# An encoder kernel with 512-token and 1024-token requests: for the short ones TensorE's slot is reordered to side products, product with V, transposes, scores

## What was changed

For short requests only, TensorE's slot h becomes: side products of the first list, product with V of head h-2, transposes of head h, scores of head h+2, side products of the second list. Before it was transposes, side products of the first list, scores, product with V, second list. In the table for the short requests `q_up0` and `q_up1` go from the first list to the second of their slots, 9 and 10. The orders of the other engines follow from the same tables: within slots 9 and 10 VectorE takes the two up products after the row maximum instead of before it, and otherwise every engine but TensorE keeps its order. The tables of the long requests are untouched.

```diff
-PREPARE = [{6: "q_lat |", 7: "| q_b/0", 8: "q_b/1 | q_lat^T", 9: "q_up0 |", 10: "q_up1 |", 12: "| q_a^T0", 14: "| q_a^T1"},
+PREPARE = [{6: "q_lat |", 7: "| q_b/0", 8: "q_b/1 | q_lat^T", 9: "| q_up0", 10: "| q_up1", 12: "| q_a^T0", 14: "| q_a^T1"},
            {6: "| q_lat", 7: "| q_b/0", 8: "q_b/1 | q_lat^T", 9: "q_up0 |", 10: "| q_up1", 12: "| q_a^T0", 14: "| q_a^T1"}]
...
                     for h, (before_mix, after_mix) in enumerate(slots(first, last, q == 0, r)):
-                        if short or h % 2:
-                            turn(h, i)
-
                         if short:
                             for name in before_mix:
                                 side(name, i)
+                            if h > 1 or not first:
+                                mix(h - 2, i)
+                        if short or h % 2:
+                            turn(h, i)
                         if h + 2 < 2 * HEADS:
                             scores(h + 2, i)
                         elif not last:
...
                         if not short and h % 2 == 0 and (h or not first):
-                            mix(h - 2, i)
-                        if short and (h > 1 or not first):
                             mix(h - 2, i)
                         if not short and h % 2 == 0 and (h or not first):
                             mix(h - 1, i)
```

## What the kernel has to compute

```python
mod = silu(c) @ w_ada + b_ada; shift, scale, gate = split(mod, 3)
h = rms_norm(x, g_norm) * (1 + scale) + shift
q_lat, kv_lat, k_rope, z_a, q_b, k_b, v_b, z_b = split(h @ w_in)   # 256|128|32|512|512|128|128|512
qa = rms_norm(q_lat, g_qa) @ w_uq          # 8 heads x 96, the last 32 rotated
kv = rms_norm(kv_lat, g_kva) @ w_ukv       # 8 heads x (64 keys + 64 values)
ya = softmax(qa @ ka.T * MLA_SCALE) @ va * silu(z_a)               # group A, heads 0..7
qb, kb = axial_rotate(rms_norm(q_b)), axial_rotate(rms_norm(k_b))  # 8 query heads, 2 key heads
yb = softmax(qb @ kb.T * GQA_SCALE) @ vb * silu(z_b)               # group B, heads 8..15
x = x + gate * (concat(ya, yb) @ w_out)
# two layers, then a last rms_norm
```

## The kernel as it stood

| | |
|---|---|
| profiled execution, time and span | 2154.11 us, 2152.3 us |
| TensorE busy over the span | 1924.3 us (89%) |
| VectorE, ScalarE, GpSimd busy | 72%, 51%, 40% |
| TensorE busy in 185 to 370 us (layer 0, short) | 169.81 of 185 us, granted clock 1.00 |
| TensorE busy in 1240 to 1400 us (layer 1, short) | 142.14 of 160 us, granted clock 1.00 |
| VectorE busy in the same two stretches | 127.41 and 104.55 us |
| TensorE's waits of the product with V (L1072) for `outputs` (L1551), same two | 4.2 and 7.4 us |
| TensorE's waits of L820 for the exponential (L1804), same two | 7.5 and 7.6 us |
| ScalarE's copy of transposed probabilities (L1816), mean of 256 | 591 ns |

### Its profile

How to read it: one execution, slowest core, us unless ns; L and a number is a source line. 1 busy time by engine, 2 the same in 40 slices (tenths; PEclk the granted TensorE clock), 3 DMA queues, 4 the chain that set the end, 5 groups by cost and what they waited for, 6 DMA issues and landing times.

```text
span 2152.3 us, 41193 instructions
## 1 busy us (share of the span) xinstructions
PE 1924.3 (89%) x16202; PEld 1163.6 (54%) x16202; DVE 1559.4 (72%) x2582; ACT 1096.9 (51%) x2266; POOL 853.7 (40%) x1344
## 2 busy tenths in 40 slices
PE   4889998997899999999888889889889999999987
PEld 1445554454555555555555555546466556556554
DVE  4567766486888888888756766648687777777774
ACT  1234345264755556666633644536375555555552
POOL 0653331197623331342207842329762233234220
PEclk8999999999999999999999999999999999999999
DMA  9912225362355555565565001134234443444343
GB/s 323 347 41 69 79 89 179 143 259 60 70 138 147 134 124 137 140 155 148 117 189 210 21 31 40 50 139 154 53 77 95 96 88 65 95 95 80 77 86 77
DMA packets 345237, 253.79 MB, mean 118 GB/s; under 512 B 270058, under 2 KB 296784, under 8 KB 345044
## 3 DMA queue, kind: packets, MB, share of 16 engines
q1 hardware_dynamic: 345046, 251.16, 42.3%
HBM read 142.04 MB, written 39.88 MB: 85 GB/s over the span
## 4 chain that ended last, share of the span: by engine, by line
PE 57%; DVE 17%; DMA 12%; ACT 6%; issue 3%; POOL 3%; SPq 1%; DVEq 0%; ACTq 0%; POOLq 0%
PE psum L838 21%; DMA region<-hT 9%; PE psum L829 8%; PE psum L830 8%; PE psum L831 8%; PE psum L820 7%; PE psum L1072 5%; DVE nmax L1509 3%; DVE hT L1532 2%; POOL region L1881 2%; DMA hT<-h_transposed 1%; ACT region L1804 1%; ACT hT L1810 1%; DVE region L1458 1%; ACT region L1780 1%
## 5 line engine op out<-in xcount | busy, mean ns | idle before, releaser
L1509 DVE TENSOR_REDUCE nmax<-psum 128x1 f32<-128x1024 f32 (+1 forms) x384 | 398.4, 1038 | 9.2 <-PE psum L838 7.6
L820 PE MATMUL psum<-ident,region 128*128 128x128 f32 (+2 forms) x2200 | 311.7, 280 | 88.0 <-ACT region L1804 37.6
L820 PEld LDWEIGHTS psum<-ident,region 128*128 128x128 f32 (+2 forms) x2200 | 246.3, 141 | 137.7 <-ACT region L1804 53.9
L1881 POOL TENSOR_TENSOR region<-region,rope_sb 128x64 f32<-128x64 f32 (+3 forms) x384 | 174.9, 476 | 263.4 <-DVE region L1463 253.4
L838 PE MATMUL psum<-KTa,region 96*128 96x512 f16 x960 | 241.0, 382 | 20.9 <-ACT xn L1804 14.7
L829 PE MATMUL psum<-Wq,hT 128*128 128x512 f16 (+1 forms) x640 | 226.6, 354 | 19.4 <-DVE region L1478 10.0
L1816 ACT ACTIVATE PT_next<-psum 128x512 f16<-128x512 f32 x256 | 139.7, 591 | 178.0 <-PE psum L820 177.6
L830 PE MATMUL psum<-Wq,hT 128*128 128x512 f16 (+1 forms) x640 | 226.3, 354 | 0.0
L831 PE MATMUL psum<-Wq,hT 128*128 128x512 f16 (+1 forms) x640 | 226.2, 353 | 0.0
L838 PE MATMUL psum<-KTb,region 128*128 128x512 f16 x640 | 170.2, 380 | 14.5 <-ACT xn L1804 9.1
L1525 DVE TENSOR_TENSOR PT_next<-psum,PT_next 128x512 f16<-128x512 f32 x256 | 164.1, 682 | 20.3 <-ACT PT_next L1816 20.2
(11 more groups left out here) (222 smaller groups left out, 3980.5 us busy)
## 6 DMA issues: line engine op xcount, KB each, us to landing
Wq<-w_in_parts SPq DMA_DIRECT2D x16, 896.0 KB, 6.5
hT<-h_transposed SPq DMA_DIRECT2D x24, 512.0 KB, 4.2
Va<-in_w_ada SPq DMA_DIRECT2D x12, 1024.0 KB, 5.2
h_transposed<-parts SPq DMA_DIRECT2D x20, 512.0 KB, 3.0
Wout<-in_w_out SPq DMA_DIRECT2D x4, 2048.0 KB, 12.2
Wout<-in_w_out SPq DMA_DIRECT2D x16, 512.0 KB, 4.6
w_in_parts<-parts SPq DMA_DIRECT2D x14, 512.0 KB, 2.8
parts<-in_w_in SPq DMA_DIRECT2D x14, 512.0 KB, 4.5
```

Source lines behind the costliest of these rows:

```text
L820: return nc.tensor.transpose(out, in_, ident[0:n, 0:n])
L1509: last = nc.vector.reduce_max(nmax[:, h:h + 1], scores_buf(h, S), AX_X, negate=True)
L1881: mul = lambda out, a, b: nc.gpsimd.tensor_tensor(out, a, b, ALU.mult)
```

## On the chip

The kernel now needs 1.1% more time.

With the change the kernel takes 2182.12 us, median of four runs (2179.96 to 2187.87), against 2153.82 us for four runs before it. The ratio of the timed runs is 1.0114 (95% interval 1.0082 to 1.0145), about 24.6 us slower; the two medians by themselves lie 28.3 us apart, a ratio of 1.0131, inside that interval. The profiled execution took 2183.31 us, with a span of 2181.4 us. It has the same instructions as before; the lines after the first edit carry a number one lower (L1550 is `outputs`, L1551 before).

A forecast was written before the change was run, and what follows sets the result against it. TensorE, busy about 90%, sets the pace in the short requests, so order only wins or loses its idle time. Terms 12.6 - 6.3 + 2.6 = 8.9 us slower, shaded to 8, gave 2160 us, range 2145 to 2174.

The forecast's parts named there:

- The wait before the product with V of head 0 grows: Short tile boundaries, three per layer: later `outputs` and scores of head 4 lose 2.3 us (layer 1), 1.9 (layer 0): plus 12.6.
- The third wait: Layer-1 tile, 1.24 us before the first up product: becomes 0.6 us and about 1 us before head 8's product; a draw.
- Late tanh of the gates z_a and z_b: Slots 1 and 4: z_a some 0.8 us later; z_b delays head 6's exponential 1.3 us, unhidden in two last tiles: plus 2.6.
- The side product q_lat fills the wait for the exponential of head 6: Slot 6, 1.79 us wait before the transposes: saves 1.6 us in three layer-1 tiles, 0.5 in three of layer 0: minus 6.3.
- The strongest way to the other side: Waits for exponentials, 15.1 us in two stretches, vanish; boundary loss under 1 us each: 2143 us; faster by over 0.3% given 0.2.

The follow-up runs named there:

- both repairs: Changed kernel, with products with V of heads 0 and 8 behind the scores and transposes ahead of z_a/1 and z_b/1 in slots 1 and 4: 2157.77 us, ratio 0.9981.

## Review

### Why the prediction was wrong

The prediction was 2160 us, in a range of 2145 to 2174; the kernel takes 2182.12 us (ratio 1.0114, 1.0082 to 1.0145). The direction, slower, was right, and so was the mechanism at head 0; the size was about a third of what was measured, 8 us for some 25. Two steps failed. TensorE's work behind the longer stop was priced at the full clock, where it ran at the lower one; and the wait that moved to the product with V of head 8 was taken as a draw, where the second half of the tiles lost 6.8 us.

The main cause is the new place of the product with V, ahead of the slot's transposes and scores. Those of heads 0 and 8 have to wait until VectorE has read the bank they write to. In the old order the transposes and scores of the slot were already issued when TensorE stopped there; in the new one they stand behind the stop, so VectorE, which needs these scores next, stops too. With only these two products put back behind the scores the kernel took 2171.03 us where the kernel before took 2161.14 (ratio 1.0032 instead of 1.0114): about 18 of 25 us gone. With the product with V moved alone, and nothing else of the change, it took 2203.24 us against the same 2161.14 (ratio 1.0201).

In the eight short tiles the kernel lost 22.2 us where the prediction's terms add up to 8.9: 9.5 us in layer 0 where they give 5.5, and 12.7 us in layer 1 where they give 3.4. In layer 1 TensorE's busy time grew by 8.3 us, nearly the 9.3 that are missing there; in layer 0 it grew by 0.8 only, so that miss is idle time.

Point by point. Lag is how much later the exponential of a head starts than in the kernel before; its growth from one head to the next is summed over the eight short tiles.

- **The wait before the product with V of head 0 grows, at six tile boundaries, 12.6 us.** The mechanism was right and the term undersized: at heads 3 and 4 the lag grew by 17.8 us, 6.4 in layer 0 where 5.7 had been counted and 11.3 in layer 1 where it was 6.9. One wait in layer 1 grew from 2.22 to 4.18 us, and VectorE's wait for the scores of head 4 was forecast as 1.45 us and measured as 3.10, because the transposes and scores in it ran at half clock.
- **The clock, left out of the sum.** This is the largest missing term. Every step priced TensorE's work at the durations of the kernel before. After the stop of 4.18 us the granted clock was 0.52 from 1325 to 1332 us, where the kernel before had 1.00 at the same place. Two tiles of layer 0 price it: behind the same stop of 3.37 us, the product with V, the transposes and the scores took 1.68 us until VectorE could go on at a granted clock of 1.00, and 3.05 us at 0.50. Over the short tiles the clock was at its lower level, 1.2 instead of 2.4 GHz, for 44.4 us, against 17.1 before, and the same matmuls took 437.75 us instead of 428.68. That is 9.1 of the 22.2 us by which the tiles grew; the other 13.1 us are idle time. No run here held the clock and let only the idle time grow, so the split is that of busy and idle time, not of two separate experiments. The page "TensorE: Matmul & The Clock Gate" of the Trainium skill, in "Part 1: The HAM clock gate (the "warmup" mystery)", says that the clock is set by how busy the array has been recently, with 1.2 and 2.4 GHz as its two levels; this trace agrees in that the granted clock is 1.00 or 0.50 throughout and fell during the stop of 4.18 us.
- **The third wait, before the first up product, is a draw: it gets smaller, and a new one of about 1 us comes before the product with V of head 8.** In the third tile of layer 1 the two waits were 0.58 and 0.42 us, as forecast. Over the eight tiles the exponentials of heads 11 and 12 did cancel, the first 8.1 us won and the second 8.0 lost, but the lag grew by another 6.8 us up to head 15, which the sum had at nothing. Of the 8.0 us at head 12, 6.0 are in the first and last tiles of both layers, which were not priced by themselves for this wait. With the products with V of heads 0 and 8 put back behind the scores, heads 9 to 15 together lost 0.8 us instead of 6.8. The late up products are a gain here: with them early again and all else of the change left in, the kernel took 2196.75 us, a ratio of 1.0164.
- **Late tanh of the gates z_a and z_b, because ScalarE takes the slot's transposes first.** Right in kind. With only the transposes of slots 1 and 4 put ahead of the gates again the kernel took 2175.9 us, a ratio of 1.007 instead of 1.0114; with that and the two products with V put back, 0.9981 instead of 1.0032 for the products alone. At z_a 0.8 us of delay had been counted, and the repair takes 0.87 us off between the exponentials of heads 2 and 3 in the third tile of layer 1 (from 0.68 lost to 0.19 won), so this size held. At z_b it was undersized: at head 6 the lag grew by 5.9 us over the eight tiles, where 2.6 us had been counted, for the last tiles alone.
- **The side product q_lat fills the wait for the exponential of head 6, 6.3 us gained.** Right: at head 8 the lag shrank by 6.8 us, and in the short request of layer 1 TensorE's waits for exponentials fell from 15.3 to 3.0 us. It was no net gain, as over the same stretch its waits for `outputs` grew from 7.4 to 18.3 us.
- **The strongest way to the other side, 2143 us, in which many small waits for exponentials vanish.** It named them rightly, but its condition, a loss under 1 us at each tile boundary, was far off (3.5 to 3.9 us at heads 3 and 4 in layer 1). With both the blocked products and the transposes of slots 1 and 4 put back, which keeps the other moves, the kernel took 2157.77 us against 2160.97, a ratio of 0.9981 (0.996 to 1.0002): the loss is gone, and a gain isn't clear of noise.

### What to carry to other kernels

On an engine that works in order, where a wait stands can matter more than how long it is: put an instruction that waits for a slow reader behind the work that this same reader needs next, or both engines stop. Side work that depends on nothing can go ahead of a wait at no loss, as here with only the side products moved (ratio 0.9998), but look at what the engines behind it serve first; side work put behind the scores can fill such a stop (with the up products taken out of that place the ratio rose from 1.0114 to 1.0164). When an order change lengthens a stop of a busy TensorE, ask what the work behind it takes at half clock as well: here 3.05 us instead of 1.68. The Trainium skill, on the page "Perfetto Trace Analysis" under "Optimization Strategy", advises to find the gaps of the engine that one optimizes for and what releases them; this trace agrees that the gap was ended by VectorE's `outputs`, and what made the gap dear was who stood waiting behind it, VectorE itself: its waits for scores in layer 1's short request went from 2.0 to 22.4 us.

### What the runs showed of the hardware that had not been expected

A stop of 2.22 us before a product with V left the granted clock at 1.00 in the 14 us around it in the kernel before; a stop of 4.18 us was followed by 0.52 over 7 us. It is no sharp rule of the length of the stop: in the changed kernel the same stop of 3.37 us was followed by 1.00 in one tile (196.79 to 198.47 us) and by 0.50 in the next (271.62 to 274.67 us), and in the kernel with both repairs a stop of 2.26 us was followed by 0.76. Low-clock time in the short tiles (17.1 us before, 44.4 after, 30.7 with the two products put back, 51.2 with the product with V alone moved, 23.9 with both repairs) follows the idle time (49.0, 62.1, 50.7, 73.8 and 42.3 us) only roughly.

The 7 us after the stop in the kernel with both repairs:

```profile
1311.00:1318.00 7.00, 6.69 (x51) 0.76 0.00 0
```
